# Spreading a query and a new key to all partitions: four TensorE transposes of a column read with step zero, in place of a product of ones with four diagonals

## The chip, the cores and the metric

One Trainium2 chip, all 8 cores, one launch. Every core runs the same program on data of its own; nothing passes between cores. The metric is the device time in microseconds (us) of the slowest core, and the median over runs is the number that counts.

## What is computed

One layer of a decoder trunk, for a prompt of 1024 tokens and for 8 sample tokens (one for each core). Each layer projects the normalised input with one matrix and feeds three branches:

```python
u = rms_norm(x, ln_pre) @ w_in          # qa, ka, va, ga | xb, gb | qc, kc, vc, gc
A = diff_attn(qa, ka, va)               # 4 heads, two softmaxes each; the sample reads a paged cache of 4096 keys
B = rg_lru(causal_conv(xb))             # gated linear recurrence
C = dilated_attn(qc, kc, vc)            # windows (128,1), (512,4), (2048,16)
y = x + rms_norm(concat(A * silu(ga), B * silu(gb), C * silu(gc)) @ w_out, ln_post)
```

The part that the change touches belongs to the sample token. Its scores against the cache are dot products of one query vector with many keys, and its score against itself is one with its new key:

```python
s_past = einsum("bqhcd,bkhcd->bhcqk", q, k_past) * scale
s_new  = einsum("bqhcd,bkhcd->bhcqk", q, k_new) * scale
```

## The kernel before, in words

Each core owns 128 tokens of the prompt and one sample token. A projection is made transposed, features in the partitions and tokens in the free dimension, so that a column of 128 features is one half of a query or key of 256. The 24 weight tiles of 128 features come in the order `W_ORDER`; the 12 that all tokens need (`big`, three chunks of 342 tokens each) are multiplied as three products of split float32 parts (L1278 to L1280), the others (`own`, 130 tokens) as one float32 product (L1357). Everything is laid down in one list of steps, `STEPS`, built from `W_ORDER` and the table `AFTER`, which says what work stands behind which chunk. Every engine walks the same list and takes its own part of each step, in that order; semaphores join them. PSUM results go to numbered slots: four banks in turn for most jobs (`R`), two double banks for scores and transposes (`S`); TensorE waits before a job until the slot's earlier content was read (`slot_free`), and readers count on `slot_read` (`evacuated`, `tile_ready`).

The sample token's keys lie in the cache with one key in each partition, so VectorE multiplies each chunk of gathered keys (`kch`, L1035, and L1037 for the sum) with the query spread over all partitions, and the query stands in the 128 partitions of column 129 of `qf` (two tiles for each branch), the new key in a column of `us`. The spreading has three steps for each of the branches A (argument 0) and C (argument 1):

- `dg` on VectorE (L1226, L1227): the identity matrix times a column, four times, gives four diagonal matrices in `dg` [128, 4, 128].
- `rep` on TensorE (L1465): ones[128,128] transposed times `dg`, 512 columns, puts into every partition the four vectors, 512 numbers, in one PSUM bank.
- `rep` on ScalarE (L754) copies the bank to SBUF, and `rep` on VectorE (L1045, L1046) makes the new score from the copy.

`dg` 0 stands behind chunk `qa1` and `rep` 0 behind chunk 0 of `kc0`, between the transposes `turn` 1 and `vturn` `va0` (both L1406). `dg` 1 stands behind chunk 0 of `xb2`, where VectorE comes to it after the last chunk of keys (`k_used`), and `rep` 1 behind chunk 2 of `xb2`, ahead of the gate products `gatef` 4 (L1459) and the projection of `gb2` (L1357).

`transpose` is a TensorE instruction like a matmul: the tile to be turned is loaded as the weight, and the identity is streamed through it. L1406 uses it for blocks of 128 by 128.

Of the kernel before, what the change touches and what calls it, by code (L numbers as in the profile page):

```python
# [17 lines left out]
P = 128  # L18
# [9 lines left out]
OW = TW - OWN0  # L28
# [5 lines left out]
W_BR = 256  # L34
# [4 lines left out]
CH = 4  # L39
NCH = PPP // CH  # L40
# [7 lines left out]
ALU = mybir.AluOpType  # L48
# [12 lines left out]
BIG_NO = {n: i for i, n in enumerate(BIG)}  # L61
Q_TILES = ["qa0", "qa1", "qc0", "qc1"]
# [17 lines left out]
AFTER = {  # L80
    ("qa0", 0): [("gather", 2)],
    ("xb0", 0): [("par", 0)],
    ("qa1", 0): [("sA", 0), ("dg", 0), ("kout", "ka1")],
    ("va0", 0): [("gather", 0)],
    ("va0", 1): [("sA", 1), ("expA", 0), ("prob", 0), ("expA", 1), ("gather", 1)],
    ("va0", 2): [("kout", "ka0"), ("prob", 1), ("conv", 0)],
# [7 lines left out]
    ("kc1", 0): [("lru3", 0), ("turn", 2)],  # L94
    ("kc1", 1): [("kout", "kc0")],
    ("kc1", 2): [("conv", 1)],
    ("xb2", 0): [("pack", 0), ("turn", 3), ("sC", 0), ("kch", 7), ("gate", "gb1"), ("dg", 1)],
    ("xb2", 1): [("gatef", 3)],
    ("xb2", 2): [("rep", 1), ("scale", 0), ("gatef", 4), ("scale", 1)],
    ("gb2", 0): [("cch", 0), ("gatef", 5), ("lru1", 1)],  # L100
# [110 lines left out]
def build(nc, a, o):  # L211

    with ExitStack() as ctx:
        def sem(name):
            return ctx.enter_context(nc.semaphore(name))

        top = [-(-nc.sbuf_base // 32) * 32]

        def at(name, shape, dt=F32):
            size = 4  # L220
            for n in shape[1:]:
                size *= n
            size = -(-size // 32) * 32
            t = nc.alloc_sbuf_tensor_at(name, shape, dt, offset=top[0])
            top[0] += size
            assert top[0] <= nc.sbuf_usable_end, (name, top[0], nc.sbuf_usable_end)
            return t
# [62 lines left out]
        p_base = top[0]  # L290
# [1 line left out]
        top[0] = p_base  # L292
        wpad = at("wpad", [P, PPP, 32])
        top[0] = p_base + 4 * CH * W_BR
        top[0] = p_base
        dg = at("dg", [P, 4, P])
        top[0] = p_base + 4 * CH * W_BR
        top_c = top[0]
        top[0] = v_base
        sq[2] = at("sq2", [P, TW])  # L300
# [15 lines left out]
        ident, ones, bones = at("ident", [P, P]), at("ones", [P, P]), at("bones", [P, P])  # L316
        g_base = top[0]
        gate = at("gate", [P, KT, OW])
# [8 lines left out]
        qf = at("qf", [P, 4, OW])  # L327
# [3 lines left out]
        us = at("us", [P, len(BIG)])  # L331
# [29 lines left out]
        def bank(job, width=512):  # L361
            return ps[:, BANK[job], 0:width]
# [27 lines left out]
        job_done = sem("job_done")  # L390
# [16 lines left out]
        conv_first, conv_done = sem("conv_first"), sem("conv_done")  # L407
        lru_a, lru_t, lru_xi, lru_sq = sem("lru_a"), sem("lru_t"), sem("lru_xi"), sem("lru_sq")
        lru_om, lru_rt, lru_mix = sem("lru_om"), sem("lru_rt"), sem("lru_mix")
        dg_done, k_used, sn_done = sem("dg_done"), sem("k_used"), sem("sn_done")  # L410
        mx_done, mdiag_done, centred, sexp_done, ds_done = (sem("mx_done"), sem("mdiag_done"), sem("centred"),
                                                            sem("sexp_done"), sem("ds_done"))
        v_summed, so_done, smix_done = sem("v_summed"), sem("so_done"), sem("smix_done")
# [8 lines left out]
        def evacuated(eng, job):  # L422

            eng.wait_ge(slot_read[SLOT[job]], USE_NO[job] + 1)
# [350 lines left out]
        def _(dve):  # L775
# [392 lines left out]
            for kind, arg in STEPS:  # L1168
# [4 lines left out]
                if kind == "gate":  # L1173
                    i = GATE_NO[arg]
# [39 lines left out]
                    scan(arg)  # L1214
                if kind == "par":
                    parameters()
                if kind == "dg":
                    s_ = "ac"[arg]
                    if arg == 1:
                        dve.wait_ge(k_used, NCH)  # L1220
                    for i in range(2):
                        evacuated(dve, ("own", f"q{s_}{i}"))
                        evacuated(dve, ("big", f"k{s_}{i}", 2))
                        q = Q_TILES.index(f"q{s_}{i}")
                        n = BIG_NO[f"k{s_}{i}"]
                        dve.tensor_scalar(dg[:, i, :], ident[:], qf[:, q, OW - 1:OW], None, ALU.mult)  # L1226
                        ins = dve.tensor_scalar(dg[:, 2 + i, :], ident[:], us[:, n:n + 1], None, ALU.mult)  # L1227
                    ins.then_inc(dg_done, 1)
                if kind == "rep":
                    job_complete(dve, ("rep", arg))  # L1230
                    new_scores(arg)
# [30 lines left out]
                if kind == "yend":  # L1262
# [5 lines left out]
                    for part in Y_PARTS:  # L1268
                        n = part.stop - part.start
# [4 lines left out]
        def _(pe):  # L1274
# [40 lines left out]
            for k in range(KT):  # L1315
                pe.wait_ge(xh_done, k + 1)
                for p in range(3):
                    if p == 2:
                        pe.wait_ge(xl_done, k + 1)
                    for j in first:  # L1320
                        _, n, c = j
                        t = W_NO[n]
                        for i, piece in enumerate(PIECES):
                            if c == 0 and p < 2 and k == piece.start:
                                pe.wait_ge((wh_piece, wl_piece)[p], 2 * i + t + 1)
                        ins = pe.matmul(bank(j, CW), (wh, wl, wh)[p][t][:, k, :], (xh, xh, xl)[p][:, k, c * CW:(c + 1) * CW],  # L1326
                                        start=(k == 0 and p == 0), stop=(k == KT - 1 and p == 2))
# [7 lines left out]
            for kind, arg in STEPS:  # L1335
                js = jobs_of(kind, arg)
                if kind == "pro":
                    continue
                if kind == "big":
# [7 lines left out]
                    for k in range(KT):  # L1347
                        ins = project(bank(j, CW), t, k, slice(c * CW, (c + 1) * CW), k == 0, k == KT - 1)
                    ins.then_inc(job_done, 1)
                if kind == "own":  # L1350
# [5 lines left out]
                    for k in range(KT):  # L1356
                        ins = pe.matmul(bank(j, OW), wraw[W_SLOT[t]][:, k, :], xo[:, k, :], start=(k == 0), stop=(k == KT - 1))  # L1357
                    ins.then_inc(job_done, 1)
                if kind == "sA":
# [10 lines left out]
                    for i in range(2):  # L1370
                        for p, j in enumerate(js):
                            r = slice(DKA * (2 * p + i), DKA * (2 * p + i + 1))
                            ins = pe.matmul(banks(j)[:, 512 * i:512 * i + 512], qf[r, t, 0:P],  # L1373
                                            full_of(f"ka{t}")[r, 512 * half:512 * half + 512], start=True, stop=True)
                            if i:
                                ins.then_inc(job_done, 1)
                if kind == "sC":
# [12 lines left out]
                    for q, keys, at_ in heads:  # L1390
                        ins = pe.matmul(banks(j)[:, at_ + NEAR:at_ + FAR], q, keys[:, FAR2:S], start=True, stop=True)
                    ins.then_inc(job_done, 1)
                if kind in ("turn", "vturn"):
# [11 lines left out]
                    for b in range(NQ):  # L1405
                        ins = pe.transpose(banks(j)[:, b * P:(b + 1) * P], parts[b], ident[:])  # L1406
                    ins.then_inc(job_done, 1)
                if kind == "pv":
# [4 lines left out]
                    f = (arg % 2) * P  # L1413
                    if arg < 2:
                        for h in range(2):
                            evacuated(pe, ("turn", 2 * arg + h))
                        for b in range(NQ):
                            for h, r in ((0, LO), (1, HI)):
                                ins = pe.matmul(ps[r, BANK[j], 0:P], vnat[:, b, f + 64 * h:f + 64 * h + 64], PT[h][:, b, :],  # L1419
                                                start=(b == 0), stop=(b == NQ - 1))  # L1420
# [39 lines left out]
                        ins.then_inc(job_done, 1)  # L1460
                if kind == "rep":

                    pe.wait_ge(dg_done, arg + 1)
                    slot_free(pe, js[0])
                    pe.matmul(bank(js[0]), ones[:], dg[:].rearrange("p i n -> p (i n)"), start=True, stop=True).then_inc(job_done, 1)  # L1465
                if kind == "smax1":
                    pe.wait_ge(mx_done, 1)
                    slot_free(pe, js[0])
# [157 lines left out]
```

## Time and profile before

| | |
|---|---|
| median of 3 runs | 241.1 us (241.04 to 241.73) |
| profiled execution, slowest core's span | 239.3 us (core 6; the eight cores 237.4 to 239.3) |
| what the median has beyond that span | 1.8 us |
| TensorE busy | 229.9 us, 96% |
| VectorE busy | 173.5 us, 72% |
| ScalarE busy | 125.2 us, 52% |
| GpSimd busy | 42.0 us, 18% |
| mean granted TensorE clock | 0.990 to 0.993 on the eight cores |

The span runs from the first to the last instruction of one profiled execution; its own device time is not among the times shown, so the 1.8 us is the median less the span. PE is the matmul side of TensorE and PEld its weight load, DVE is VectorE, ACT ScalarE, POOL GpSimd. A busy time counts an instruction from start to end, and matmuls overlap, so a group's busy time is more than the time by which it moves the next one back; the chain of waits, in which each piece lasts only until the next one begins, gives the latter.

### The profile page before, as it was taken

What the parts mean: (1) busy time and instruction counts of PE and PEld (TensorE: products, weight loads), DVE (VectorE), ACT (ScalarE), POOL (GpSimd) and SP (SyncE); (2) the same over time, 40 slices, a digit from 0 to 9 for tenths busy, and PEclk for the clock granted to TensorE, in tenths of its full rate; (3) what the DMA queues carried; (4) which work ended last, traced back from release to release, by engine and by line L of the source; (5) the groups of instructions that cost most, each with busy time, mean ns of one, the idle gap of its engine ahead of it and who ended that gap; (6) DMA issues with size and microseconds to landing.
All of it is one profiled execution on the core that took longest, in us unless ns stands there. A gap on an engine that the chain in (4) does not pass through costs nothing.

```text
span 239.3 us, 4487 instructions; the slowest of 8 cores (237.4 to 239.3 us)
## 1 busy us (share of the span) xinstructions
PE 229.9 (96%) x1768; PEld 208.3 (87%) x1768; DVE 173.5 (72%) x341; ACT 125.2 (52%) x184; POOL 42.0 (18%) x29
## 2 busy tenths in 40 slices
PE   8999999999999999999999999998999999999980
PEld 8999979989998689999988698994898886899970
DVE  0469999994797889899988767984793733583426
ACT  2669956103645677523575697238926219754120
POOL 0000001055003240743503005002504400000000
PEclk9999999999999999999999999999999999999996
DMA  4888946632350247467440501710571670059702
GB/s 94 287 267 304 326 124 191 262 97 92 100 164 3 88 123 247 149 210 165 99 167 0 158 20 27 232 41 0 177 177 49 203 279 3 0 189 276 267 1 89
DMA packets 13001, 34.39 MB, mean 144 GB/s; under 512 B 2356, under 2 KB 5172, under 8 KB 12980
## 3 DMA queue, kind: packets, MB, share of 16 engines
q1 hardware_dynamic: 10532, 25.62, 33.3%
q0 software_dynamic: 2304, 8.39, 11.2%
q10 hardware_dynamic: 144, 0.10, 0.5%
q8 instruction: 14, 0.23, 0.4%
q14 instruction: 7, 0.06, 0.1%
HBM read 33.02 MB, written 1.08 MB: 142 GB/s over the span
## 4 chain that ended last, share of the span: by engine, by line
PE 86%; DMA 4%; ACT 3%; DVE 3%; SPq 1%; issue 1%; ACTq 0%
PE ps L1278 16%; PE ps L1279 15%; PE ps L1280 15%; PE ps L1357 9%; PE ps L1326 7%; PE ps L1305 6%; DMA x_all<-in_xT 4%; PE ps L1406 4%; PE ps L1459 3%; PE ps L1373 2%; PE ps L1486 2%; PE ps L1419 2%; ACT ti L735 1%; PE ps L1427 1%; PE ps L1286 1%
## 5 line engine op out<-in xcount | busy, mean ns | idle before, releaser
L1278 PE MATMUL ps<-xh,wh 128*128 128x342 f32 x216 | 71.1, 329 | 0.7 <-ACT ti L735 0.4
L1279 PE MATMUL ps<-xl,wh 128*128 128x342 f32 x216 | 69.1, 320 | 0.0
L1280 PE MATMUL ps<-xh,wl 128*128 128x342 f32 x216 | 69.0, 319 | 0.0
L1278 PEld LDWEIGHTS ps<-xh,wh 128*128 128x128 f32 x216 | 40.7, 188 | 5.9 <-issue 5.9
L1279 PEld LDWEIGHTS ps<-xl,wh 128*128 128x128 f32 x216 | 40.7, 189 | 0.0
L1280 PEld LDWEIGHTS ps<-xh,wl 128*128 128x128 f32 x216 | 40.7, 188 | 0.0
L570 POOL TENSOR_TENSOR wl<-wraw,wh 128x1024 fp32r<-128x1024 f32 x9 | 23.6, 2617 | 60.7 <-ACT wh L608 60.6
L1357 PEld LDWEIGHTS ps<-xo,wraw 128*128 128x128 f32 x192 | 22.7, 190 | 1.4 <-issue 1.3
L1357 PE MATMUL ps<-xo,wraw 128*128 128x130 f32 x192 | 23.8, 276 | 0.1
L584 POOL DMA_INDIRECT cbuf<-in_cache_a_k,index x8 | 10.4, 1298 | 51.3 <-DVE index L827 35.3
L608 ACT ACTIVATE wh<-wraw 128x1024 fp32r<-128x1024 f32 x9 | 9.5, 1054 | 18.0 <-DMA wraw<-in_w_in 18.0
L886 DVE TENSOR_TENSOR full<-ps,rstd 128x342 f32<-128x342 f32 x24 | 12.2, 509 | 8.9 <-PE ps L1280 8.8
L1305 PE MATMUL ps<-gate,wo_raw 128*128 128x130 f32 x128 | 14.6, 275 | 0.0
L1305 PEld LDWEIGHTS ps<-gate,wo_raw 128*128 128x128 f32 x128 | 14.4, 190 | 0.0
L584 POOL DMA_INDIRECT cbuf<-in_cache_a_v,index x8 | 7.9, 984 | 36.4 <-PE ps L1486 32.4
L735 ACT ACTIVATE ti<-ps,hb 64x342 f32<-64x342 f32 x24 | 13.0, 542 | 0.5
L656 ACT ACTIVATE E<-E,negmax 128x1024 f32<-128x1024 f32 x8 | 9.1, 1142 | 6.6 <-DVE negmax L919 6.6
L795 DVE SCALAR_TENSOR_TENSOR xl<-x_all,small,xh 128x1026 fp32r<-128x1026 f32 x8 | 10.3, 1287 | 2.6 <-ACT xh L616 2.5
L913 DVE CUSTOM_DVE_ANT_0 E<-ps,mask 128x512 f32<-128x512 f32 x16 | 10.2, 686 | 1.6 <-PE ps L1373 1.6
L616 ACT ACTIVATE xh<-x_all,small 128x1026 fp32r<-128x1026 f32 x8 | 9.2, 1146 | 4.0 <-DMA x_all<-in_xT 4.0
L700 ACT ACTIVATE vnat<-ps 128x1024 f32<-128x1024 f32 x4 | 4.1, 1026 | 13.2 <-PE ps L1406 13.2
L1459 PE MATMUL ps<-yc,bdiag 64*64 64x342 f32 x96 | 10.4, 468 | 0.4 <-ACT ti L735 0.2
(226 smaller groups left out, 413.6 us busy)
## 6 DMA issues: line engine op xcount, KB each, us to landing
wraw<-in_w_in SPq DMA_DIRECT2D x21, 512.0 KB, 5.6
x_all<-in_xT SPq DMA_DIRECT2D x8, 513.0 KB, 12.1
wo_raw<-in_w_out SPq DMA_DIRECT2D x8, 512.0 KB, 9.8
x_own<-in_x_own SPq DMA_DIRECT2D x1, 520.0 KB, 7.7
av<-in_c_restart SPq DMA_DIRECT2D x1, 513.0 KB, 5.4
wraw<-in_w_in SPq DMA_DIRECT2D x4, 128.0 KB, 7.2
wraw<-in_w_in SPq DMA_DIRECT2D x2, 256.0 KB, 11.7
wraw_first<-in_w_in SPq DMA_DIRECT2D x1, 512.0 KB, 17.2
```

Of the source, the lines that this page charges most:

```text
L570: pool.tensor_tensor(wl[i][:], wraw[i][:], wh[i][:].bitcast(F32), ALU.subtract).then_inc(wl_done, 1)
L584: pool.indirect_dma_start(cbuf[i % RING_C][:].rearrange("p s d -> p (s d)"), None, src, bass.IndirectOffsetOnAxis(ap=index[:, 0:1], axis=0 ...
L735: ins = act.activation(ti[dst, cols], ps[src, BANK[j], 0:CW], ACT.Tanh, bias=hb[src, 1, f:f + 1], scale=0.5)
L795: dve.scalar_tensor_tensor(out=xl[:, k, :], in0=xraw[k][:], scalar=small[:, G_PRE + k:G_PRE + k + 1], in1=xh[:, k, :].bitcast(F32), op0=AL ...
L886: dve.tensor_tensor(full_of(n)[:, cols], bank(j, CW), rstd[:, cols], ALU.mult).then_inc(slot_read[SLOT[j]], 1)
L1278: pe.matmul(out, wh[i][:, k, :], xh[:, k, cols], start=start, stop=False)
L1279: pe.matmul(out, wh[i][:, k, :], xl[:, k, cols], start=False, stop=False)
L1280: return pe.matmul(out, wl[i][:, k, :], xh[:, k, cols], start=False, stop=stop)
L1305: ins = pe.matmul(bank(j, OW), wo_raw[n][:, k, :], gate[:, k, :], start=(i == 0 and k == tiles[0]), stop=(i == 2 and k == tiles[-1]))
L1326: ins = pe.matmul(bank(j, CW), (wh, wl, wh)[p][t][:, k, :], (xh, xh, xl)[p][:, k, c * CW:(c + 1) * CW], start=(k == 0 and p == 0), stop=(k ...
L1357: ins = pe.matmul(bank(j, OW), wraw[W_SLOT[t]][:, k, :], xo[:, k, :], start=(k == 0), stop=(k == KT - 1))
L1459: ins = pe.matmul(ps[out, BANK[j], 0:CW], bdiag[r, f, g, r], yc[r, c * CW:(c + 1) * CW], start=True, stop=True)
```

## The change

The step `dg` is taken out of the program: both entries in `AFTER`, the eight VectorE instructions, the tile `dg` and its semaphore. In `rep`, TensorE now makes four transposes in place of the one product. The weight of each is a single column (of `qf` or of `us`), read 128 times with step zero (`to_broadcast`), and each fills 128 columns of the same PSUM bank. The four waits for the producers of these columns, which VectorE had in `dg`, stand on TensorE now. `ones` is no longer read here. The ScalarE copy and what follows is unchanged.

```diff
-    ("qa1", 0): [("sA", 0), ("dg", 0), ("kout", "ka1")],
+    ("qa1", 0): [("sA", 0), ("kout", "ka1")],
...
-    ("xb2", 0): [("pack", 0), ("turn", 3), ("sC", 0), ("kch", 7), ("gate", "gb1"), ("dg", 1)],
+    ("xb2", 0): [("pack", 0), ("turn", 3), ("sC", 0), ("kch", 7), ("gate", "gb1")],
...
-                if kind == "dg":
-                    s_ = "ac"[arg]
-                    if arg == 1:
-                        dve.wait_ge(k_used, NCH)
-                    for i in range(2):
-                        evacuated(dve, ("own", f"q{s_}{i}"))
-                        evacuated(dve, ("big", f"k{s_}{i}", 2))
-                        q = Q_TILES.index(f"q{s_}{i}")
-                        n = BIG_NO[f"k{s_}{i}"]
-                        dve.tensor_scalar(dg[:, i, :], ident[:], qf[:, q, OW - 1:OW], None, ALU.mult)
-                        ins = dve.tensor_scalar(dg[:, 2 + i, :], ident[:], us[:, n:n + 1], None, ALU.mult)
-                    ins.then_inc(dg_done, 1)
...
                 if kind == "rep":
 
-                    pe.wait_ge(dg_done, arg + 1)
+                    for i in range(2):
+                        evacuated(pe, ("own", f"q{'ac'[arg]}{i}"))
+                        evacuated(pe, ("big", f"k{'ac'[arg]}{i}", 2))
                     slot_free(pe, js[0])
-                    pe.matmul(bank(js[0]), ones[:], dg[:].rearrange("p i n -> p (i n)"), start=True, stop=True).then_inc(job_done, 1)
+                    s_ = "ac"[arg]
+                    columns = [qf[:, Q_TILES.index(f"q{s_}{i}"), OW - 1:OW] for i in range(2)] \
+                        + [us[:, BIG_NO[f"k{s_}{i}"]:BIG_NO[f"k{s_}{i}"] + 1] for i in range(2)]
+                    for i, column in enumerate(columns):
+                        ins = pe.transpose(bank(js[0])[:, i * P:(i + 1) * P], column.to_broadcast([P, P]), ident[:])
+                    ins.then_inc(job_done, 1)
```

TensorE around `rep` 0, before. One row is an instruction; in brackets stand the semaphores that it waits for.

```order
L1406 MATMUL ps<-ident,E_78 128x128 [waits slot_read5,prob_done]
L1406 MATMUL ps<-ident,E_78 128x128 x7
L1465 MATMUL ps<-dg,ones 128x512 [waits slot_read0,dg_done]
L1406 MATMUL ps<-ident,full_69 128x128 [waits slot_read1,slot_read4,slot_read0,slot_read3]
L1406 MATMUL ps<-ident,full_69 128x128 x7
L1278 MATMUL ps<-xh,wh_65 128x342 [waits slot_read1,wl_done]
```

The same place in the changed kernel, whose line numbers are lower by 9 (`rep`) to 15:

```order
L1391 MATMUL ps<-ident,E_78 128x128 [waits slot_read5,prob_done]
L1391 MATMUL ps<-ident,E_78 128x128 x7
L1456 MATMUL ps<-ident,qf 128x128 [waits slot_read3,slot_read2,slot_read0,slot_read6]
L1456 MATMUL ps<-ident,qf 128x128
L1456 MATMUL ps<-ident,us 128x128 x2
L1391 MATMUL ps<-ident,full_69 128x128 [waits slot_read1,slot_read4,slot_read0,slot_read3]
L1391 MATMUL ps<-ident,full_69 128x128 x7
L1263 MATMUL ps<-xh,wh_65 128x342 [waits slot_read1,wl_done]
```

One product of 512 columns became four of 128, in the midst of sixteen other transposes; no other instruction of TensorE moved.

VectorE around `dg` 1, before:

```order
L1037 TENSOR_REDUCE sc<-prod 128x32 [waits dve_link]
L1177 SCALAR_TENSOR_TENSOR gate<-gth,gate 128x130 [waits th_done,k_used]
L1226 TENSOR_SCALAR dg<-ident,qf 128x128 [waits slot_read1,slot_read2,k_used]
L1227 TENSOR_SCALAR dg<-ident,us 128x128
L1226 TENSOR_SCALAR dg<-ident,qf 128x128 [waits slot_read1,slot_read2]
L1227 TENSOR_SCALAR dg<-ident,us 128x128
L886 TENSOR_TENSOR full_68<-ps,rstd 128x342 [waits rstd_done,job_done]
L885 TENSOR_TENSOR us<-ps,rstd 128x1 [waits rstd_done,job_done]
L886 TENSOR_TENSOR full_68<-ps,rstd 128x342
L1045 TENSOR_TENSOR prod<-rep 128x256 [waits slot_read0,job_done]
```

The changed kernel, from the same row on:

```order
L1034 TENSOR_REDUCE sc<-prod 128x32 [waits dve_link]
L1174 SCALAR_TENSOR_TENSOR gate<-gth,gate 128x130 [waits th_done,k_used]
L883 TENSOR_TENSOR full_68<-ps,rstd 128x342 [waits rstd_done,job_done]
L882 TENSOR_TENSOR us<-ps,rstd 128x1 [waits rstd_done,job_done]
L883 TENSOR_TENSOR full_68<-ps,rstd 128x342
L1042 TENSOR_TENSOR prod<-rep 128x256 [waits slot_read0,job_done]
```

The four L1226 and L1227 went, as did the four of `dg` 0, and the rows around them closed up.

## Rows read from the trace of the kernel before

**Rows 1.** The page: the span, busy time of TensorE, and the chain that ended last by engine.

```profile
span 239.3 us, 4487 instructions; the slowest of 8 cores (237.4 to 239.3 us)
...
PE 229.9 (96%) x1768; PEld 208.3 (87%) x1768; DVE 173.5 (72%) x341; ACT 125.2 (52%) x184; POOL 42.0 (18%) x29
...
PE 86%; DMA 4%; ACT 3%; DVE 3%; SPq 1%; issue 1%; ACTq 0%
```

**Rows 2.** Chain of waits, 70 to 74 us: start, length, what (x instructions).

```profile
70.94 0.16 PE ps L1280
71.10 0.87 PE ps L1406 x8
71.97 0.86 PE ps L1465 x2
72.83 0.87 PE ps L1406 x8
```

**Rows 3.** Chain of waits, 131 to 136 us.

```profile
131.62 0.86 PE ps L1465 x2
132.48 0.74 PE ps L1459 x8
```

**Rows 4.** Chain of waits at other transposes, at 120, 189 and 211 us.

```profile
120.61 0.87 PE ps L1406 x8
121.49 0.82 PE ps L1389 x32
...
189.07 1.14 PE ps L1406 x8
...
211.13 1.81 PE ps L1406 x16
```

**Rows 5.** Weight loads of L1406, stride 4 (full) and step 1 (E), ns min/median/max.

```profile
L1406 PEld LDWEIGHTS ps<-ident,full x8: 143/208/218, 189.0 to 189.8; 128*128 128x128 f32 x8
...
L1406 PEld LDWEIGHTS ps<-ident,E x8: 140/141/142, 211.8 to 212.6; 128*128 128x128 f32 x8
```

**Rows 6.** VectorE in order of time at `dg` 0: start, us, line, what.

```profile
54.76 0.28 DVE L1226 TENSOR_SCALAR dg<-ident,qf 128x128 f32<-128x128 f32 x1
...
55.55 0.52 DVE L886 TENSOR_TENSOR full<-ps,rstd 128x342 f32<-128x342 f32 x1
```

**Rows 7.** VectorE and GpSimd at `dg` 1, in order of time.

```profile
127.28 2.38 POOL L570 TENSOR_TENSOR wl<-wraw,wh 128x1024 fp32r<-128x1024 f32 x1 [9.99 <-ACT wh L608]
127.31 2.44 DVE L1226 TENSOR_SCALAR dg<-ident,qf 128x128 f32<-128x128 f32 x1
...
130.26 0.50 DVE L886 TENSOR_TENSOR full<-ps,rstd 128x342 f32<-128x342 f32 x1
...
131.66 0.16 DVE L885 TENSOR_TENSOR us<-ps,rstd 128x1 f32<-128x1 f32 x1 [0.90 <-PE ps L1280]
```

**Rows 8.** Who waited for L1465; longest waits of PE: us in all, times, longest us.

```profile
  ACT rep L754: 3.2, 1
...
PE ps L1312 <- DVE ones L784: 1.1, 1, 1.1
PE ps L1278 <- ACT ti L735: 0.4, 1, 0.4
```

**Rows 9.** ScalarE after `rep` 1, in order of time.

```profile
132.52 0.60 ACT L754 ACTIVATE rep<-ps 128x512 f32<-128x512 f32 x1 [3.18 <-PE ps L1465]
...
135.98 0.55 ACT L729 ACTIVATE tr<-ps,hb 128x342 f32<-128x342 f32 x1 [1.06 <-PE ps L1459]
```

**Rows 10.** A weight load that waits for VectorE; ScalarE ahead of the wait at 166 us.

```profile
143.60 0.09 PEld L1469 LDWEIGHTS ps<-ident,mx 128*12 128x12 f32 x1 [0.18 <-DVE mx L1058]
...
162.85 0.55 ACT L729 ACTIVATE tr<-ps,hb 128x342 f32<-128x342 f32 x1 [0.60 <-PE ps L1459]
```

**Rows 11.** Windows: length, busy (x instructions) of each engine, granted TensorE clock (PEclk), DMA.

```profile
core 6: us, PE busy (x) PEld busy (x) DVE busy (x) ACT busy (x) POOL busy (x), PEclk, DMA share, GB/s
211.00:215.00 4.00, 4.00 (x38) 4.00 (x37) 3.77 (x11) 2.88 (x3) 0.00 (x0) 1.00 0.72 256
```

More of the change, by code:

```diff
@@ L294, in build @@
         top[0] = p_base + 4 * CH * W_BR
-        top[0] = p_base
-        dg = at("dg", [P, 4, P])
-        top[0] = p_base + 4 * CH * W_BR
         top_c = top[0]
@@ L409, in build @@
         lru_om, lru_rt, lru_mix = sem("lru_om"), sem("lru_rt"), sem("lru_mix")
-        dg_done, k_used, sn_done = sem("dg_done"), sem("k_used"), sem("sn_done")
+        k_used, sn_done = sem("k_used"), sem("sn_done")
         mx_done, mdiag_done, centred, sexp_done, ds_done = (sem("mx_done"), sem("mdiag_done"), sem("centred"),
```

## The prediction

> **What bounds the kernel.** I read the page first: its busy times and the chain that ended last [rows 1]. TensorE is busy for 229.9 of 239.3 us and the chain lies on it for 86%. The list of waits agrees: PE stands idle 1.1 us at the start, before any data is there, and otherwise 0.4 us at most in one kind of wait, for ScalarE's L735 [rows 8]. So a microsecond counts when it is TensorE's, and VectorE's and ScalarE's count only where TensorE stands behind them. Next I looked for the changed work in the chain. Both products of ones with the diagonals are pieces of it, between work of TensorE that follows on without a gap: at 71.97 us 0.86 us long, at 131.62 us again 0.86 us [rows 2, 3]. These are the lengths to use; the page's mean of one matmul counts the overlap with its neighbour too. Last come VectorE's diagonals in order of time [rows 6, 7] and what stands behind the copy [rows 9].
>
> **What goes from TensorE.** Two products, each two instructions (x2) and 0.86 us of chain: 1.72 us.
>
> **What comes to TensorE.** Four transposes each time, 128 columns wide. The kernel already turns blocks of just this shape: eight take 0.87 us in the chain at 71.10, 72.83 and 120.61 us, 0.109 us each [rows 2, 4], and sixteen in a row take 1.81 us, 0.113 us each [rows 4]. The new ones differ in one thing, that the weight is read 128 times from one address. No row shows a step of zero on a weight load. The nearest rows are loads at step 1 and at step 4: 141 ns and 208 ns long in the middle [rows 5]. The longer ones hardly slow the stream: the eight at step 4 ahead of `vc0`'s copy take 1.14 us, 0.143 us each, and that includes the change from a product 32 wide before them [rows 4]. The upper end by these rows is 0.143 us. The lower end is the pace at which TensorE streams columns where it is fastest, 342 columns of a split product in 0.16 us [rows 2]: 128 columns in 0.06 us, if the load is what holds the transposes to 0.109 us and a single address frees it. I take 0.109 us, because the sixteen at 211 us keep almost that pace although eight of them have the load of 208 ns: a load would have to be longer than both kinds in the rows before it shows fully. Four transposes are then 4 x 0.109 = 0.44 us (0.24 to 0.57). The gain is 0.86 - 0.44 = 0.42 us each time (0.29 to 0.62), 0.85 us for both, unrounded (0.57 to 1.24).
>
> A rule of the Trainium skill would make more of it. On the page TensorE: Matmul & The Clock Gate, under Terms (xbus), transposition of float32 is called four times faster. Against a product of 128 columns, which at the pace of rows 2 is 0.86 / 4 = 0.215 us, four times faster is an estimated 0.054 us, and the sum would be 239.8 us. The trace contradicts the rule for whole blocks: 0.109 us is only twice as fast [rows 2].
>
> **Waits that move to TensorE.** `rep` had two, for the slot and for `dg_done`; it now has up to four in a row, for the query tiles, the last key chunks and the slot. All of their producers were done long before: VectorE itself passed the same waits at 54.76 and 127.31 us, 17 and 4 us ahead of TensorE [rows 2, 3, 6, 7]. What passing four of them costs is shown by the scores of branch C (L1389, which waits for three key chunks and the query): they follow transposes that began at 120.61 and last 0.87 us, at 121.49 [rows 4], with no gap. I cost the waits at nothing. Behind them stand the transposes of `va0` at `rep` 0 and the gate products at `rep` 1, and all of TensorE's later work, so a gap would count in full.
>
> **What goes from VectorE.** The first four diagonals run from 54.76 to 55.55 us, 0.8 us [rows 6]. The second four run from 127.31 to 130.26 us, 2.95 us, since the first of them takes 2.44 us where its like take 0.28 us; it ends as GpSimd's split of a weight tile, 127.28 us + 2.38 us, ends [rows 7]. That is 3.7 us of VectorE, and I cost it at nothing. Behind the second four stands the eviction of `xb2`'s chunk 1, at 130.26 us, and then VectorE idles for 0.90 us until TensorE has the next chunk done [rows 7]. It had caught up, so it can only idle longer. TensorE wanted that eviction for the slot of `rep` 1 at 131.62 us and had it at 130.76 us. The cover is thin but not used up, and it grows with the change.
>
> **Does the gain last to the end?** Behind `rep` 0, ScalarE is still busy with the copy of the transposes before it (L689), so the spread query comes hardly sooner; TensorE moves on. Behind `rep` 1 ScalarE waited 3.18 us for the product and starts 0.85 us sooner, with VectorE behind it [rows 9]. The wait that is late next is the row maximum at 143.60 us: a weight load waits 0.18 us for VectorE's L1058 [rows 10]. Its own chain goes back over ScalarE's L742 and L729 to TensorE's gate products, for which ScalarE idled 1.06 us at 135.98 us [rows 9], so it moves with TensorE. The same holds for the stretch at 163 us in which ScalarE paces TensorE: it begins with a wait of 0.60 us for TensorE [rows 10]. The weight loads of later tiles are issued when TensorE ends a job and move too.
>
> **Sum.** 239.3 - 0.85 = 238.45 us of span. The median has 1.8 us beyond the span, which the change doesn't touch: 241.1 - 0.85 = 240.25 us, 0.35% less. A measurement of this kernel can tell about 0.3%, 0.72 us, from no change; its three runs lie 0.69 us apart.
>
> **The rivals.**
> - *Step zero is read more slowly than a block.* At step 4's 0.143 us the result is 241.1 - 0.57 = 240.5 us; if a load of 208 ns [rows 5] were not hidden at all, four take 0.83 us, the gain is 0.03 us each time, and the result is 241.0 us. Both count as no change. For it: no row shows such a load. Against: rows 5 show that even a 50% longer load is mostly hidden. 0.20.
> - *The gain is hidden anyway.* TensorE comes 0.42 us sooner to work for which VectorE or ScalarE is the later, in the dense stretch from 75 to 127 us or at 143 us, and waits there. 240.7 us with one half lost, 241.1 us with both. Against: VectorE keeps PE waiting only at the start [rows 8] and its weight load at 143 us [rows 10]. 0.10.
> - *The load paces, and gets shorter.* The load is shorter than a block's and the transposes run at 0.06 us each: gain 1.24 us, 239.9 us. For it: the loads overlap each other in the rows. Against: nothing in them tells a load's length from its pace. 0.06.
> - *The single address is served one read at a time, and the change is slower.* The place is the four loads in both `rep`. It decides from the point where four transposes take longer than the product, 0.86 / 4 = 0.215 us each; slower by 0.72 us needs 0.215 + 0.09 = 0.305 us each, 241.8 us. Against: the longest load in the rows is 0.218 us [rows 5]. 0.03.
> - *Transposes let the clock fall.* After the change twenty stand in a row, some 2.2 us. If TensorE went from 2.4 to 1.2 GHz there, everything on it would take twice as long: with 1.57 us of its work at the low level the gain is gone and 0.72 us lost, 241.8 us. Against: the granted clock is 1.00, the level of 2.4 GHz, in the sixteen at 211 us and right behind them [rows 11]. 0.02. The Trainium skill speaks for this rival: TensorE: Matmul & The Clock Gate, Part 4: PE-mode transpose, says that transposes don't count as activity for the clock gate as matmuls do. By that rule the time would lie above 241.1 us; the trace shows no sign of it.
>
> That the change does something else than it says is excluded by its form: a weight whose 128 columns are the same column, against the identity, leaves that column's 128 numbers in every partition, as the product did.
>
> **Chances.** The forecast 0.59, the rivals 0.20, 0.10, 0.06, 0.03 and 0.02. The forecast lies only 0.13 us beyond what can be told, and the scatter of a median puts a quarter of it within 0.3%: of the 0.59, 0.45 faster and 0.14 same. With the rivals: faster 0.45 + 0.06 and 0.04 of the first, 0.55; same 0.40; slower 0.05. The range takes in the upper gain of 1.24 us at 239.9 us with 0.2 us for scatter, 239.7 us, and no gain with 0.2 us above it, 241.3 us.
>
> **What would show it.** In the chain after: each `rep` is a piece x4 of 0.44 us, with the next piece right behind it; longer pieces mean the load, a gap before them means the waits. The new loads should be near 0.14 us long. VectorE idles more around 128 us and no instruction of it lasts 2.4 us there. The wait at the row maximum stays near 0.18 us; if it grew, the gain was hidden. The forecast is wrong if the span falls by less than 0.5 or by more than 1.1 us.

## The result and the profile after

The changed kernel takes 240.14 us (median of 20 runs), the kernel before, run beside it, 241.07 us (20 runs). The ratio is 0.9968, with a 95% interval of 0.9955 to 0.998: 0.32% faster, which is 0.77 us by the ratio and 0.93 us by the medians. The prediction was 240.25 us and a gain of 0.85 us. Some executions of these kernels, the kernel before included, fall into a slower state in which most often the cores of one die are granted a lower clock (about 270 us for the kernel before), and the medians, counts and ratios leave them out.

The page of the changed kernel, to be set against [rows 1]:

```profile
span 238.4 us, 4485 instructions; the slowest of 8 cores (236.7 to 238.4 us)
...
PE 228.4 (96%) x1772; PEld 208.7 (88%) x1772; DVE 170.1 (71%) x333; ACT 124.9 (52%) x184; POOL 42.3 (18%) x29
```

The span fell by 0.9 us, from 239.3. That is the slowest core of one execution against the slowest core of another, and what stands ahead of the first `rep` and behind the last product differs from core to core by as much, so it is a weak measure. TensorE has four matmul-side instructions more and 1.5 us less of busy time; VectorE has eight instructions and 3.4 us less.

The chain of waits at the two `rep` steps (start, length, what), as [rows 2] and [rows 3] had it:

```profile
70.04 0.16 PE ps L1265
70.20 0.87 PE ps L1391 x8
71.07 0.44 PE ps L1456 x4
71.51 0.87 PE ps L1391 x8
...
130.30 0.44 PE ps L1456 x4
130.74 0.74 PE ps L1444 x8
```

Each `rep` is now 0.44 us where it was 0.86. Starts and lengths add up without a remainder: 70.20 + 0.87 = 71.07, 71.07 + 0.44 = 71.51, 130.30 + 0.44 = 130.74. The four waits that moved to TensorE leave no gap.

Line L1456 by itself, the new transposes with their weight loads (ns min/median/max):

```profile
L1456 PEld LDWEIGHTS ps<-ident,qf x4: 134/136/137, 70.8 to 130.1; 128*128 128x128 f32 x4
...
L1456 PEld LDWEIGHTS ps<-ident,us x4: 135/136/137, 71.0 to 130.4; 128*128 128x128 f32 x4
```

A load with step zero is 136 ns long, a block's 141 [rows 5]. VectorE and GpSimd in order of time around the place where the second diagonals were, for [rows 7], and VectorE where the first were, for [rows 6]:

```profile
125.96 2.38 POOL L567 TENSOR_TENSOR wl<-wraw,wh 128x1024 fp32r<-128x1024 f32 x1 [10.62 <-ACT wh L605]
125.99 0.51 DVE L883 TENSOR_TENSOR full<-ps,rstd 128x342 f32<-128x342 f32 x1
130.34 0.16 DVE L882 TENSOR_TENSOR us<-ps,rstd 128x1 f32<-128x1 f32 x1 [3.84 <-PE ps L1265]
...
54.69 0.52 DVE L883 TENSOR_TENSOR full<-ps,rstd 128x342 f32<-128x342 f32 x1 [0.91 <-PE ps L1265]
```

VectorE stands idle 3.84 us where it stood idle 0.90: the 2.95 us of the diagonals became waiting. At the first place it stands idle 0.91 us. Last, the weight load that waits for the row maximum, for [rows 10]:

```profile
141.86 0.09 PEld L1461 LDWEIGHTS ps<-ident,mx 128*12 128x12 f32 x1 [0.20 <-DVE mx L1055]
```

It waits 0.20 us, before 0.18, and comes at 141.86 us, before at 143.60. Of these 1.74 us, 0.90 lay ahead of the first `rep` in the two profiled executions (the transposes in front of it start at 70.20 and at 71.10 us), so they are no gain of the change. A measure free of that start is the time from the transposes ahead of `rep` 0 to the last product of the statistics. Where that last product begins in the changed kernel, and in the kernel before:

```profile
230.38 0.51 PE ps L1515 x2
```

```profile
232.12 0.51 PE ps L1523 x2
```

230.38 - 70.20 = 160.18 us on core 2 after, and 232.12 - 71.10 = 161.02 us on core 6 before. Over the eight cores of each execution the medians are 160.19 us (160.12 to 160.50) and 161.05 us (161.01 to 161.25). I call this the **stretch** below (the word interval stands for the 95% interval of a ratio). It fell by 0.86 us and tells edits apart that whole runs, which scatter by over 1 us, hardly do.

### The profile page after: what moved, and what is told of

It is laid out like the page before. It is cut to its first block, busy times and chain, and to the rows that moved or that the text cites. A ratio compares the mean times of both kernels' runs of the same rounds, so it can differ in the third digit from the quotient of the medians.

```text
span 238.4 us, 4485 instructions; the slowest of 8 cores (236.7 to 238.4 us)
## 1 busy us (share of the span) xinstructions
PE 228.4 (96%) x1772; PEld 208.7 (88%) x1772; DVE 170.1 (71%) x333; ACT 124.9 (52%) x184; POOL 42.3 (18%) x29
## 4 chain that ended last, share of the span: by engine, by line
PE 92%; DVE 3%; ACT 3%; issue 1%; ACTq 0%
PE ps L1263 16%; PE ps L1264 15%; PE ps L1265 15%; PE ps L1311 10%; PE ps L1342 9%; PE ps L1290 6%; PE ps L1391 4%; PE ps L1297 4%; PE ps L1444 3%; PE ps L1358 2%; PE ps L1478 2%; PE ps L1404 2%; ACT ti L732 1%; PE ps L1412 1%; PE ps L1271 1%
## 5 line engine op out<-in xcount | busy, mean ns | idle before, releaser
L567 POOL TENSOR_TENSOR wl<-wraw,wh 128x1024 fp32r<-128x1024 f32 x9 | 22.0, 2450 | 61.0 <-ACT wh L605 60.9
L581 POOL DMA_INDIRECT cbuf<-in_cache_a_k,index x8 | 10.4, 1299 | 49.0 <-DVE index L824 33.2
L581 POOL DMA_INDIRECT cbuf<-in_cache_a_v,index x8 | 9.7, 1211 | 36.4 <-PE ps L1478 32.4
L1010 DVE TENSOR_TENSOR_SCAN yc<-av,ti 128x1026 f32<-128x1026 f32 x4 | 11.1, 2768 | 0.1
```

Source lines behind the costliest of these rows:

```text
L567: pool.tensor_tensor(wl[i][:], wraw[i][:], wh[i][:].bitcast(F32), ALU.subtract).then_inc(wl_done, 1)
L581: pool.indirect_dma_start(cbuf[i % RING_C][:].rearrange("p s d -> p (s d)"), None, src, bass.IndirectOffsetOnAxis(ap=index[:, 0:1], axis=0 ...
L1010: link(dve.tensor_tensor_scan(yc[:], av[:], ti[:], 0.0, ALU.mult, ALU.add))
```

## The experiments

The theory (T): TensorE's 2 x 0.42 us are the whole gain, VectorE's 3.7 us are worth nothing, and step zero costs what a block costs. The rivals: the gain comes from VectorE, freed of the diagonals beside GpSimd's split; the transposes are paced by their loads, so another way of reading moves the sum; a row of transposes lowers the clock; and, since the point is to have the vectors spread, TensorE need not do it at all.

### Only the second product replaced

From the kernel before, `dg` 1 out and only `rep` 1 made of transposes:

```diff
-    ("xb2", 0): [("pack", 0), ("turn", 3), ("sC", 0), ("kch", 7), ("gate", "gb1"), ("dg", 1)],
+    ("xb2", 0): [("pack", 0), ("turn", 3), ("sC", 0), ("kch", 7), ("gate", "gb1")],
...
-                if kind == "rep":
+                if kind == "rep" and arg in (1,):
```

> Only the second spreading (branch C, at 131 us) is done by transposes; the first keeps its diagonals and its product. Theory T (the gain is TensorE's: 0.86 us of product against 0.44 us of transposes, each time): one half of the gain, 0.42 us, 240.6 us, ratio 0.998; the chain shows 0.86 us at 71 us and 0.44 us at 131 us. Rival V (the gain comes from VectorE, freed of 0.8 us at the first place and of 2.95 us at the second, where one instruction lasted 2.44 us): four fifths of it, 240.4 us, ratio 0.997.

Measured: 240.81 us (11 runs), the kernel before 241.31 us (28 runs); ratio 0.9985, interval 0.9973 to 0.9997. The 0.998 of the theory lies within that interval and the 0.997 of the rival just outside, too near for whole runs to decide alone. Its chain holds both forms:

```profile
72.54 0.86 PE ps L1477 x2
...
132.19 0.44 PE ps L1471 x4
```

The stretch does: it is 160.65 us in this kernel, 0.40 us less than before and 0.46 us more than with both replaced. The gain is two nearly equal halves. Had VectorE's instruction of 2.44 us mattered, the second place, where it stands, would have given more than the first.

### Transposes, with the diagonals still made

From the kernel before, `rep` as in the changed kernel; VectorE makes all eight diagonals, and nothing reads them:

```diff
-                    pe.wait_ge(dg_done, arg + 1)
+                    for i in range(2):
+                        evacuated(pe, ("own", f"q{'ac'[arg]}{i}"))
+                        evacuated(pe, ("big", f"k{'ac'[arg]}{i}", 2))
...
-                    pe.matmul(bank(js[0]), ones[:], dg[:].rearrange("p i n -> p (i n)"), start=True, stop=True).then_inc(job_done, 1)
...
+                        ins = pe.transpose(bank(js[0])[:, i * P:(i + 1) * P], column.to_broadcast([P, P]), ident[:])
+                    ins.then_inc(job_done, 1)
```

> Transposes at both places, but VectorE still makes all eight diagonals, which nobody reads. T: the whole gain, 240.2 us, ratio 0.9965; one diagonal still lasts about 2.4 us beside GpSimd's split. V: no gain, 241.0 us, ratio 1.000.

Measured: 240.44 us (12 runs) beside 241.31 us; ratio 0.9971, interval 0.9956 to 0.9986. The stretch in the trace is 160.19 us, that of the changed kernel. VectorE and GpSimd in order of time:

```profile
126.84 2.38 POOL L570 TENSOR_TENSOR wl<-wraw,wh 128x1024 fp32r<-128x1024 f32 x1 [10.00 <-ACT wh L608]
126.87 2.44 DVE L1226 TENSOR_SCALAR dg<-ident,qf 128x128 f32<-128x128 f32 x1
...
129.82 0.50 DVE L886 TENSOR_TENSOR full<-ps,rstd 128x342 f32<-128x342 f32 x1
131.22 0.16 DVE L885 TENSOR_TENSOR us<-ps,rstd 128x1 f32<-128x1 f32 x1 [0.90 <-PE ps L1280]
```

The long instruction is there again, the eviction behind it comes 2.95 us later than it could, and the whole gain is there too. So VectorE's part of the change is worth nothing that can be measured.

### The product kept, without diagonals

The other half alone: from the changed kernel, `rep` is again one product of ones, with the gate weights `bdiag` (ready long before) in place of the diagonals. The spread vectors are thus other numbers, and the sample's scores with them; TensorE waits once for the arrival of `bdiag` in place of the four waits, and the work and the waits behind are the same.

```diff
-                    for i, column in enumerate(columns):
-                        ins = pe.transpose(bank(js[0])[:, i * P:(i + 1) * P], column.to_broadcast([P, P]), ident[:])
-                    ins.then_inc(job_done, 1)
+                    pe.matmul(bank(js[0]), ones[:], bdiag[:, 0:2].rearrange("p f g n -> p (f g n)"), start=True, stop=True).then_inc(job_done, 1)
```

> VectorE makes no diagonals, and TensorE keeps its product of 512 columns, of ones with another tile (the gate weights), so the spread vectors are other numbers and the sample token's scores with them. T: no gain, 241.0 us, ratio 1.000, two pieces of 0.86 us in the chain. V: the whole gain, 240.2 us, ratio 0.9965.

Measured: 241.23 us (12 runs) beside 241.31 us; ratio 1.0007, interval 0.9988 to 1.0026. The stretch in the trace is 161.04 us, before 161.05. The chain, and VectorE in order of time:

```profile
71.03 0.86 PE ps L1449 x2
...
130.67 0.86 PE ps L1449 x2
...
130.71 0.16 DVE L882 TENSOR_TENSOR us<-ps,rstd 128x1 f32<-128x1 f32 x1 [3.84 <-PE ps L1265]
```

VectorE has its 3.84 us of idle time as in the changed kernel, and the kernel is as slow as before. The two experiments say the same from both sides: the rival on VectorE falls.

### Three ways to read the weight

To measure the price of a transpose by itself, 64 more of them stand ahead of the four of `rep` 1, in four groups of 16: a block, a column at step zero, a block at step 4, a block again. They write to `rep`'s own bank, which the four then overwrite.

```diff
+                        for _ in range(16):
+                            pe.transpose(bank(js[0])[:, 0:P], bdiag[:, 0, 0, :], ident[:])
...
+                            pe.transpose(bank(js[0])[:, 0:P], columns[0].to_broadcast([P, P]), ident[:])
...
+                            pe.transpose(bank(js[0])[:, 0:P], bdiag[:, 0:2].rearrange("p f g n -> p (f g n)")[:, 0:512:4], ident[:])
...
+                            pe.transpose(bank(js[0])[:, 0:P], bdiag[:, 1, 0, :], ident[:])
```

> The changed kernel with 64 more transposes ahead of the four at 131 us, in four groups of sixteen that differ in the tile read as weight alone: a block of 128 contiguous columns, one column at step zero, 128 columns at step 4, a block again. Their results are overwritten. L (a load at step zero paces like a block): 0.109 us each in all groups, about 1.75 us a group, 7 us in all, and a granted clock of 1.00; only step 4's loads are longer (208 against 141 ns). Z (a single address is served more slowly or faster): the second group differs from the first, more than 2.3 us if slower by a third, about 1.0 us if the load pace vanishes. Clock rival: the granted clock falls below 1.00 in or behind the 64.

Measured, in one execution: 248.42 us. Chain of waits:

```profile
131.92 1.75 PE ps L1457 x16
133.66 1.75 PE ps L1460 x16
135.41 1.94 PE ps L1463 x16
137.34 1.75 PE ps L1466 x16
139.09 0.44 PE ps L1468 x4
```

and the weight loads of the first three groups (ns min/median/max):

```profile
L1457 PEld LDWEIGHTS ps<-ident,bdiag x16: 138/140/142, 131.6 to 133.3; 128*128 128x128 f32 x16
...
L1460 PEld LDWEIGHTS ps<-ident,qf x16: 137/137/137, 133.4 to 135.0; 128*128 128x128 f32 x16
...
L1463 PEld LDWEIGHTS ps<-ident,bdiag x16: 196/212/212, 135.1 to 136.9; 128*128 128x128 f32 x16
```

Step zero is 1.75 / 16 = 0.109 us each, exactly a block. Step 4, whose load is half as long again, is 1.94 / 16 = 0.121 us, 11% dearer. So the rival of a slow single address falls, and so does the 0.143 us of [rows 4] as a price of the stride: 0.121 is what the stride costs in a row of 16. The groups add 3 x 1.75 + 1.94 = 7.19 us, and the stretch grew from 160.19 to 167.42 us, by 7.23: at this place a microsecond of TensorE is a microsecond at the end.

### Half the weight, half the stream

The same again, with other groups: 64 rows of weight and 64 columns streamed; a block; 64 columns of weight and 128 streamed; step zero.

```diff
+                            pe.transpose(bank(js[0])[:, 0:P // 2], bdiag[LO, 0, 0, :], ident[LO, 0:P // 2])
...
+                            pe.transpose(bank(js[0])[:, 0:P], bdiag[:, 0, 0, :], ident[:])
...
+                            pe.transpose(bank(js[0])[0:P // 2, 0:P], bdiag[:, 0, 0, 0:P // 2], ident[:])
...
+                            pe.transpose(bank(js[0])[:, 0:P], columns[0].to_broadcast([P, P]), ident[:])
```

> As before with other groups of sixteen: weight of 64 rows by 128 columns with 64 columns streamed; weight of 128 columns with 128 streamed; weight of 64 columns with 128 streamed; one column at step zero with 128 streamed. If the weight load paces transposes: half a load in the third group gives about 0.055 us each, 0.9 us, and the first group stays at 1.75 us. If the stream paces them: the first group gives about 0.9 us and the third stays at 1.75 us. If both take about 0.107 us: neither is shorter.

Measured, in one execution: 247.63 us. Chain of waits:

```profile
131.72 1.15 PE ps L1457 x16
132.87 1.90 PE ps L1460 x16
134.77 1.75 PE ps L1463 x16
136.51 1.75 PE ps L1466 x16
```

and the loads of the two halved groups:

```profile
L1457 PEld LDWEIGHTS ps<-ident,bdiag x16: 134/139/142, 131.7 to 132.6; 64*128 64x128 f32 x16
...
L1463 PEld LDWEIGHTS ps<-ident,bdiag x16: 110/111/112, 134.5 to 136.1; 128*64 128x64 f32 x16
```

With half the weight's columns the load is 111 ns instead of 140 and the pace stays at 1.75 / 16 = 0.109 us: a load that is a fifth shorter does not shorten a transpose of 128 columns. With half the columns streamed, over half the rows, the pace is 1.15 / 16 = 0.072 us while the load is as long as a block's. That speaks for the stream as what paces a transpose, but it is not shown: the rows were halved in the weight as well as in the stream, so the run can't tell columns from rows nor, for the rows, one side from the other. And the pace isn't halved, so something else takes over there. It may be the load, still 139 ns long in that group; no run here shows it. The group behind it took 1.90 us and the same block elsewhere 1.75, so some 0.15 us of the first group's work is probably counted there, which would make its pace 0.081 us. The four groups add 6.55 us, and the stretch grew by 6.5 us (166.7 less 160.19).

### Eighty transposes more

```diff
+                    if arg == 1:
+                        for _ in range(80):
+                            pe.transpose(bank(js[0])[:, 0:P], columns[0].to_broadcast([P, P]), ident[:])
```

> The changed kernel with 80 more transposes at step zero ahead of the four at 131 us, 84 in a row. L: 0.109 us each, 8.7 us more than the changed kernel, about 249 us, the granted clock 1.00 throughout. Clock rival (transposes do not count as work for the clock): the granted clock falls to the level of 1.2 GHz within or right behind the 84, products of 342 columns at 0.16 us become 0.3 us for a while, and the time is above 250 us.

Measured, in one execution: 249.5 us. The chain, and the window from 131 to 143 us (length, busy time of PE, PEld, DVE, ACT and POOL with instructions, granted clock, DMA share, GB/s):

```profile
131.40 8.73 PE ps L1457 x80
140.13 0.44 PE ps L1459 x4
140.56 0.74 PE ps L1444 x8
```

```profile
131.00:143.00 12.00, 12.00 (x110) 11.28 (x109) 2.15 (x7) 2.22 (x4) 0.00 (x0) 1.00 0.14 45
```

84 transposes in a row, 9.2 us, at a granted clock of 1.00, the level of 2.4 GHz; all 80 keep 8.73 / 80 = 0.109 us, and the gate products behind them take 0.74 us as before [rows 3], and from 143 to 150 us the clock is 1.00 as well. The stretch grew by 8.73 us (168.92 less 160.19). That a fall would be seen in such rows the next experiment shows, where TensorE stands idle from 65 us and its clock is at 0.50 from 72 us. The rival of the clock falls. The Trainium skill, TensorE: Matmul & The Clock Gate, Part 4: PE-mode transpose, has it that transposes don't count for the clock gate as matmuls do; this run contradicts it for float32 transposes of 128 columns in this kernel.

### No work of TensorE at all: both by DMA

If TensorE's time is what counts, the last 0.88 us of it could go as well. SyncE writes the four columns to DRAM, waits for them, and reads them back into all partitions; `rep` is out on TensorE and ScalarE. C's vectors get a tile of their own.

```diff
+                if kind == "spread":
...
+                    sync.dma_start(o["vec"][arg, 0].rearrange("i p -> p i"), qf[:, q:q + 2, OW - 1], allow_slow_non_contiguous=True)\
+                        .then_inc(cols_out, 16)
+                    sync.dma_start(o["vec"][arg, 1].rearrange("i p -> p i"), us[:, n:m + 1:m - n], allow_slow_non_contiguous=True)\
+                        .then_inc(cols_out, 16)
+                    sync.wait_ge(cols_out, 32 * (arg + 1))
+                    sync.dma_start(reps[arg][:].rearrange("p a n -> p (a n)"),
+                                   o["vec"][arg:arg + 1].rearrange("o a i p -> o (a i p)").to_broadcast([P, 2 * W_BR])).then_inc(rep_in, 16)
```

> Neither product nor transposes: the queue of SyncE writes the four columns to DRAM and reads them back into all 128 partitions, into a tile of its own for branch C; the copy on ScalarE goes too. T: TensorE loses both pieces of 0.86 us of the kernel before, 1.7 us, 239.4 us, ratio 0.993. Rival D (the round trip comes late, or SyncE's queue is held up behind it and weights land late): TensorE waits for a weight or VectorE for the spread vectors, and the time is 240.2 us or more; the trace would then show VectorE's new score later than 73 us or 131 us, or a wait of TensorE that was not there.

Measured: 269.7 us (the 4 counted of 6 runs) beside 241.31 us; ratio 1.1174, interval 1.1139 to 1.1208. Chain of waits, core 1, and SyncE's own wait (us in all, times, longest):

```profile
51.93 15.47 DMA out_vec<-us
68.29 10.38 DMA wraw<-in_w_in
...
138.13 17.98 DMA out_vec<-us
156.13 6.54 DMA rep<-out_vec
```

```profile
SPq L535 <- DMA out_vec<-us: 32.5, 2, 17.5
```

On this core 256 numbers of 4 bytes take 15.5 and 18.0 us from issue to landing. SyncE waits through it and has the weight tiles behind it in its order: `wraw` is asked for only at 68.3 us and lands 10.4 us later, ScalarE stands waiting for it, and VectorE and TensorE behind ScalarE. At the second place the chain goes on through the read back, 6.54 us, to VectorE's new score at 162.69 us. Windows of the same core, columns as above:

```profile
56.00:64.00 8.00, 8.00 (x55) 7.04 (x54) 3.37 (x11) 0.00 (x0) 0.00 (x0) 1.00 0.00 0
64.00:68.00 4.00, 1.11 (x10) 0.92 (x9) 0.00 (x0) 0.00 (x0) 0.00 (x0) 1.00 0.00 0
68.00:72.00 4.00, 0.00 (x0) 0.00 (x0) 0.00 (x0) 0.00 (x0) 0.00 (x0) 0.66 0.26 55
```

The DMA engines show a busy share of 0.00 from 56 to 68 us while the writes are under way: it is no lack of bandwidth. TensorE has nothing to do from 65 us on; its clock is granted at 0.66 from 68 to 72 us and at 0.50, the level of 1.2 GHz, from 72 to 80 us.

### Only the first by DMA, off SyncE's path

To give the way by DRAM its best case, C keeps its transposes; A's four columns are written from ScalarE's queue right behind chunk `qa1`, and SyncE reads them back only behind chunk 2 of `va0`.

```diff
-    ("qa1", 0): [("sA", 0), ("kout", "ka1")],
+    ("qa1", 0): [("sA", 0), ("cols", 0), ("kout", "ka1")],
...
-    ("va0", 2): [("kout", "ka0"), ("prob", 1), ("conv", 0)],
+    ("va0", 2): [("kout", "ka0"), ("spread", 0), ("prob", 1), ("conv", 0)],
```

> The second spreading (C) by transposes as in the changed kernel; the first (A) by DMA again, but so that nothing stands behind it: the four columns are written to DRAM one by one from ScalarE's queue, which is idle there from 47 to 54 us, and SyncE issues the read back into 128 partitions only nine steps later, ahead of the two weight tiles at 64 us. In the DMA version 15.5 us passed between the issue of the two writes and the last of them landing. If that was the many small elements of one transfer, four smaller transfers side by side land by about 60 us, the vectors are there by 67 us, and TensorE loses the piece of 0.86 us at 71 us against the kernel before: 239.7 us, ratio 0.994 to 0.995. If the writes take 15 us again or are slowed by the weight tiles, the read is issued at 67 us or later, the weight tiles behind it land late, and the time is 241 us or more.

Measured: 242.15 us (the 7 counted of 12 runs, 240.45 to 243.9) beside 241.15 us; ratio 1.006, interval 1.0024 to 1.0095. The chain to the next weight tile on core 2, and VectorE's first use of the spread vectors:

```profile
53.27 14.31 DMA out_vec<-us
...
68.92 9.60 DMA wraw<-in_w_in
```

```profile
75.98 0.43 DVE L1059 TENSOR_TENSOR prod<-rep 128x256 f32<-128x256 f32 x1 [3.48 <-DMA rep<-out_vec]
```

On this core the writes, now four of 128 numbers, land 14.3 us after the last was issued. On the eight cores SyncE waited 11.5 to 17.1 us for them and issued the read back between 61.6 and 67.6 us. What this costs differs from core to core within the one execution. On cores 0, 1, 4 and 5 VectorE doesn't wait for the spread vectors, and the stretch is 159.72 to 159.76 us: 0.43 to 0.47 us less than the changed kernel's 160.19, so TensorE's 0.44 us are gained in full. On core 6 VectorE waits 3.40 us for them and the next weight tile lands late as well, and the stretch is 161.00 us; on core 7, with a wait of 0.70 us, it is 160.08. The chain on core 1, and on core 6:

```profile
70.52 1.75 PE ps L1409 x16
...
230.24 0.50 PE ps L1533 x2
```

```profile
70.20 0.86 PE ps L1409 x8
71.06 7.10 DMA wraw<-in_w_in
...
231.20 0.50 PE ps L1533 x2
```

So TensorE's time counts here as the theory has it, and the late landings take more than it gives. The profiled execution took 240.62 us, 0.3 us more than the changed kernel's 240.3, and five of the seven counted ones took 242.12 us or more. In the three longest of these one core alone stands 1.7 to 3.3 us above all others, which fits a late landing on that core; no trace of such a run shows it. The slowest core sets the time, and one late core is enough. No kernel ran faster than the changed one.

## Why the prediction held, and where its reasons did not

- **What goes: 2 x 0.86 us.** Held. The kept product of the first and third experiments is 0.86 us again, and without its removal there is no gain.
- **What comes: 2 x 0.44 us.** Held, with the number of the row: 0.44 us each. The choice of 0.109 us was right, one reason given for it was incomplete: a long load does show a little (0.121 us at 212 ns), it is not quite hidden. The row at 211 us had it already: 1.81 less 0.87 us leaves 0.117 us each for the eight with the long load. The upper end of 0.143 us was too high, as it held a change from another kind of work.
- **The lower end, 0.06 us if the load paces.** Its reason was wrong. The load does shrink with step zero (136 ns against 141), and the pace doesn't follow; even a load of 111 ns leaves 0.109 us. I had set that end by the pace of split products, which stream a column nearly twice as fast; a float32 transpose of 128 columns stayed at 0.109 us with both of the shorter loads.
- **"Four times faster" in the Trainium skill (TensorE: Matmul & The Clock Gate, Terms (xbus)).** Step zero changes nothing here: 0.109 us against 0.215 us for 128 columns of the product is twice as fast, for a block and for a column alike. The 239.8 us by that figure did not come.
- **The waits at nothing.** Held: no gap at either place.
- **VectorE's 3.7 us at nothing.** Held, shown from both sides. Its 2.95 us became idle time (0.90 to 3.84 us).
- **The gain lasts to the end.** Held: the wait at the row maximum is 0.20 us against 0.18, and the stretch fell by 0.86 us, where 0.85 was expected. Three kernels with added transposes (7.19, 6.55 and 8.73 us) show a price of 1.0 us for each us at the second place.
- **The sum.** Span 238.4 us for the 238.45 forecast, and that this agrees to 0.05 us is luck. Between the two cores compared, 0.90 us went ahead of the first `rep` and 0.84 us in the stretch, and what stands behind the last product is 0.84 us longer (8.0 against 7.2 us); over the cores of the changed kernel it is 7.2 to 8.0 us. So the sign named for a wrong forecast, a span less than 0.5 or more than 1.1 us shorter, was too weak a test for a gain of this size; the stretch is the one that holds. The median is 0.11 us below the forecast, the gain 0.77 us by the ratio and 0.93 by the medians; 0.85 lies between. The changed profiled execution has 1.9 us beyond its span (240.3 less 238.4), near the 1.8 that was assumed.
- **The rivals.** Slow step zero, one address at a time, the clock and a load that paces and gets shorter are each contradicted by a measured length. That the gain is hidden is contradicted by the stretch.

## What to carry to other kernels

Where TensorE is busy all the time, count an edit in its chain pieces and test it by the time between two events on that engine: it shows 0.4 us, where whole runs scatter by 1 us. Of the ways tried here, a vector that lies in a column was spread over all partitions most cheaply by a float32 transpose of the column read with step zero (0.109 us for 128 numbers), half the price of a product of ones with diagonals, and it spares the diagonals; but nothing is won by what it spares on an engine that had idle time behind it. Sending a column over DRAM saves TensorE's time only on the cores where it lands before it is wanted: single numbers of 4 bytes landed after 9 to 18 us here, unevenly over the cores, and the slowest core counts.

## What the runs showed of the hardware

- **A stall that costs nothing.** VectorE's `tensor_scalar` of 128 columns takes 2.44 us beside GpSimd's split and ends with it, in the kernel before and in the second experiment; its like take 0.27 us. In the changed kernel the eviction that starts at the same moment (125.99 us, GpSimd's split from 125.96 us) takes 0.51 us, no longer than elsewhere. The Trainium skill, SBUF — State Buffer, Who interferes with whom, says that `tensor_scalar` can take the port pair that VectorE shares with GpSimd, under an exclusive lock, and that an instruction with at most one input from SBUF outside such modes doesn't contend; both rows agree.
- **Loads.** 111 ns for 64 columns, 137 at step zero, 140 for a block, 212 at step 4: half the columns save a fifth, and of these four only the longest slowed a transpose of 128 columns.
- **Element-wise writes to DRAM.** Two of 256 numbers landed after 15.5 and 18.0 us on core 1, with a DMA busy share of 0.00 from 56 to 68 us; of four of 128 numbers the slowest landed 9.0 us after its issue on core 5 and 14.3 us on core 2, where the share was 1.13 and 1.33 from 54 to 62 us at 56 and 47 GB/s. What the time goes into stays open.
